# A two-layer decoder trunk on one core: the filler matmuls in TensorE's gaps set to zero

**Trace summary.** How to read it: one execution, slowest core, us unless ns; L and a number is a source line. 1 busy time by engine, 2 the same in 40 slices (tenths; PEclk the granted TensorE clock), 3 DMA queues, 4 the chain that set the end, 5 groups by cost and what they waited for, 6 DMA issues and landing times.

```text
span 735.7 us, 10933 instructions
## 1 busy us (share of the span) xinstructions
PE 688.6 (94%) x4542; PEld 394.0 (54%) x4542; DVE 254.8 (35%) x709; ACT 166.4 (23%) x356; POOL 69.2 (9%) x56
## 2 busy tenths in 40 slices
PE   7999897989789999997999899999999989999996
PEld 4464454545533343334888689876654654333332
DVE  2127676424521122003344855433352532111101
ACT  2011534331102121112321542120121201221110
POOL 0001112000110000000000331110321011000000
PEclk9999999899989999999899999999999999999999
DMA  8979333003549999999106060060014649999971
GB/s 297 298 205 389 128 113 114 1 1 118 198 137 394 395 395 395 393 393 386 55 1 229 1 229 3 3 211 20 1 51 179 233 139 334 392 397 395 393 286 60
DMA packets 77026, 153.80 MB, mean 209 GB/s; under 512 B 13488, under 2 KB 15152, under 8 KB 76848
## 3 DMA queue, kind: packets, MB, share of 16 engines
q1 hardware_dynamic: 74096, 142.60, 53.7%
q0 software_dynamic: 2880, 10.49, 3.8%
HBM read 149.94 MB, written 3.15 MB: 208 GB/s over the span
## 4 chain that ended last, share of the span: by engine, by line
PE 75%; DMA 11%; DVE 6%; ACT 4%; issue 2%; SPq 1%; POOL 0%; DVEq 0%; ACTq 0%; POOLq 0%
PE bank L660 14%; PE bank L1068 11%; PE bank L1852 9%; DMA ring<-in_w_expert_in 7%; PE bank L683 6%; PE bank L645 6%; PE bank L1124 4%; PE bank L1190 4%; PE bank L1214 4%; PE bank L2017 4%; PE bank L637 2%; ACT work L1757 2%; DMA token_rows<-work 2%; DMA work<-token_rows,slot_token 1%; DMA ring<-in_w_in_even 1%
## 5 line engine op out<-in xcount | busy, mean ns | idle before, releaser
L660 PE MATMUL bank<-ring,work 128*64 128x512 f32 x512 | 114.9, 602 | 6.7 <-DMA ring<-in_w_expert_in 3.0
L1068 PE MATMUL bank<-hT,ring 128*128 128x256 f32 x384 | 90.7, 392 | 2.5 <-DVE work L1401 2.5
L660 PEld LDWEIGHTS bank<-ring,work 128*64 128x64 f32 x512 | 39.1, 139 | 80.3 <-issue 80.3
L1068 PEld LDWEIGHTS bank<-hT,ring 128*128 128x128 f32 x384 | 73.2, 195 | 14.2 <-DVE work L1401 3.4
L1852 PE MATMUL bank<-ring,hT 128*128 128x512 f32 (+1 forms) x192 | 78.6, 564 | 1.5 <-DMA ring<-in_w_in_even 1.5
L867 DVE TENSOR_TENSOR work<-work,bank 128x256 f32<-128x256 f32 x16 | 6.7, 422 | 201.7 <-ACT work L458 201.7
L683 PE MATMUL bank<-ring,work 128*64 128x512 f32 x256 | 58.5, 599 | 1.4 <-ACT work L460 1.4
L645 PE MATMUL bank<-work 128*128 128x512 f32 x128 | 57.8, 595 | 1.4 <-ACT work L464 1.4
L1852 PEld LDWEIGHTS bank<-ring,hT 128*128 128x128 f32 x192 | 35.7, 190 | 37.0 <-issue 35.3
L371 POOL TENSOR_TENSOR rstd<-rstd,const 128x1 f32<-128x1 f32 (+5 forms) x12 | 18.6, 1548 | 273.1 <-DVE rstd L361 265.2
L464 ACT ACTIVATE work<-bank 128x512 f32<-128x512 f32 x32 | 19.1, 597 | 88.0 <-PE bank L683 88.0
(11 more groups left out here) (310 smaller groups left out, 804.4 us busy)
## 6 DMA issues: line engine op xcount, KB each, us to landing
ring<-in_w_expert_in SPq DMA_DIRECT2D x32, 2048.0 KB, 18.8
ring<-in_w_expert_out SPq DMA_DIRECT2D x16, 2048.0 KB, 19.1
ring<-in_w_in_odd SPq DMA_DIRECT2D x8, 2048.0 KB, 19.6
ring<-in_w_in_even SPq DMA_DIRECT2D x5, 2048.0 KB, 10.5
ring<-in_w_out_even SPq DMA_DIRECT2D x2, 2048.0 KB, 15.9
ring<-in_w_out_odd SPq DMA_DIRECT2D x2, 2048.0 KB, 8.4
token_rows<-work POOLq DMA_DIRECT2D x4, 512.0 KB, 4.3
const<-in_tables SPq DMA_DIRECT2D x1, 1135.0 KB, 10.4
```

The costliest lines, as they stand in the source:

```text
L660: done = pe.matmul(bank[2][halves[e], :], picked[:, kt, halves[e]], by_k(slots[e])[:, kt, :], start=(kt == 0), stop=(kt == KT - 1))
L1068: last = pe.matmul(bank[b % 2][:, 0:T], by_k(n % SLOTS)[:, k, p * P:(p + 1) * P], hT[:, k, :], start=(k == 0), stop=(k == KT - 1))
```

**Timings so far.**

| what | before |
|---|---|
| time, median of 3 runs | 742.86 us (739.28 to 743.45) |
| the profiled execution's own time | 737.51 us |
| its span | 735.7 us |
| TensorE busy | 688.6 us (94%), 4542 matmuls |
| mean granted TensorE clock | 0.981 |
| granted clock at 196-202, 202-205, 205-210, 210-215 us (router of layer 0) | 1.00, 0.59, 0.56, 1.00 |
| granted clock at 337-342, 342-346, 346-349 us (norm of layer 1) | 0.71, 0.94, 1.00 |
| granted clock at 349-354, 354-358, 358-364, 364-370 us (start of the odd mixer) | 0.87, 0.50, 0.87, 1.00 |
| granted clock at 590-600, 600-604 us (router of layer 1) | 0.83, 1.00 |
| 16 products of line 1068, later in the odd mixer | 3.72 us |
| 32 input products of a later pair (line 660) | 7.04 us |
| bytes moved at 604-608 us and at 681-690 us | 0 and 387 GB/s |
| share of the chain that ended last | PE 75%, DMA 11%, DVE 6%, ACT 4% |

**Computes.**

```python
def reference(x, ...):
    for layer in range(2):
        h = rms_norm(x, norm_mix[layer])
        x = x + (even_mixer(h, ...) if layer == 0 else odd_mixer(h, ...))
        h = rms_norm(x, norm_ffn[layer])
        x = x + hierarchical_moe(h, ...)
    return x

def hierarchical_moe(h, ...):          # 256 tokens, width 1024, 16 experts in 4 groups
    g_sel = argmax(xt @ w_rg + b_rg)                 # one group for a token
    e_in = (xt @ w_re + b_re)[token, g_sel]
    top_v, top_i = top_k(e_in, 2)                    # two experts in it
    w_top = softmax(top_v) * p_group
    gu = einsum('nd,edf->nef', xt, w_ein)            # 1024 -> 2 x 256
    act = silu(gu[..., :256]) * gu[..., 256:] * gates
    return einsum('nef,efd->nd', act, w_eout)        # 256 -> 1024
```

**Change tried.** The four counts of filler matmuls become zero, so that the helper writes nothing; every wait and every other instruction stays. Five calls go from 50 + 2 x (20 + 4 + 34) = 166 matmuls to none. The eight zero-writing matmuls ahead of the router (they clear the banks of the sums) stay.

```diff
-        WARM = {"mix norm": 50, "router": 20, "places": 4, "rows": 34}
+        WARM = {"mix norm": 0, "router": 0, "places": 0, "rows": 0}
 
         def keep_warm(pe, n, b):
             for _ in range(n):
                 pe.matmul(bank[b][:, 0:256], zeros, finite, start=True, stop=True)
```

**Estimate beforehand.** The prediction took TensorE to wait for other engines at the gaps and to be the path behind each. Its terms, 2.6 + 1.0 + 0.5 + 5, made about +9 us, 742.9 to 752 us, range 746 to 757 us.

**Effect.** About level: a run takes 0.48% more time than it did.

| | before | after |
|---|---|---|
| time, median | 740.13 us (20 runs, 733.49 to 746.29) | 742.49 us (20 runs, 740.33 to 749.73) |
| ratio of the times | 1 | 1.0048, interval 1.0025 to 1.0071 |
| profiled execution, its span | 737.51 us, 735.7 us | 744.43 us, 742.6 us |
| mean granted clock in the profiled execution | 0.981 | 0.949 |

A forecast was written before the change was run, and what follows sets the result against it.

The forecast's parts named there:

- Fillers cost the path nothing, and their removal buys nothing: At the gaps: TensorE idles behind each filler anyway, 0.37 us at the norm, 0.80 us at layer 1's rows; no time gained.
- First pair of layer 1: Layer 1's turned rows and input product: without the filler they run slow as in layer 0, +2.6 us to the end.
- Rank and slot matmuls of both routers: Small matmuls in the routers of both layers: they go cold too, an estimated +0.5 us each.
- Layer 0, +0.5 us: Layer 0's first pair: already cold with the fillers in place, so little is added, +0.5 us.
- The mixer's norm, +5 us: Norm's 16 transposes and line 1040's 128 tiny matmuls: at most double, +6.8 us, partly hidden, so +5; 48 products add nothing.
- The strongest way to the other side: Behind the gaps: tiny matmuls restore the clock at once, second pair's loads hide the rest, 742 us; within 0.5% given 0.10.

**Why the prediction was wrong.**

The forecast was +9 us, to 752 us, from four terms (first pair of layer 1 2.6, small matmuls of the routers 1.0, layer 0 0.5, the mixer's norm 5); measured were +3.6 us (ratio 1.0048, interval 1.0025 to 1.0071) and a median of 742.49 us, outside the range of 746 to 757. The direction and the clock as the cause held. Two terms failed: the norm's was more than twice too large, and that of the small router matmuls has no place on the path.

**The main cause** of the slower kernel is TensorE's clock behind the gaps. With no fillers it stands at the lower level, 1.2 GHz, when the norm's transposes and layer 1's first pair of experts begin (granted clock 0.50 at 348 to 352 and at 604 to 608 us). What shows it: with all 166 fillers left in but 2 columns wide instead of 256, the kernel took 741.89 against 739.24 us, ratio 1.0048, the same loss, and layer 1's first input product 8.81 us instead of 7.09. The other way round, 22 more fillers in layer 0, where the clock had fallen in the kernel before too, sped that layer's product up from 8.85 to 7.09 us, while the same 22 made 2 columns wide left it at 8.61. What the loss splits into is read from traces alone, since dropping one set of fillers at a time gave 1.0013 (interval 0.9978 to 1.0048) and 1.0006 (0.9964 to 1.0047), too near to zero to tell.

**Fillers cost the path nothing, and their removal buys nothing.** This held in the traces of before and after: TensorE then waits 7.40 us at the norm instead of 0.37, for data that come no sooner. It does not hold in every run. With the fillers of the norm alone left in, the 50 matmuls began at the lower level, took 8.39 us instead of 7.24 and held the transposes up by 0.6 us.

**First pair of layer 1, +2.6 us.** The trace of after has it: from the router to the first output product 26.45 instead of 23.97 us, +2.48. But the step took one trace of before for every run. In four traces with all three fillers of layer 1's router the stretch took 23.97, 22.76, 23.88 and 26.84 us, mean 24.36; in three without them or with narrow ones 26.45, 26.69 and 26.61, mean 26.58. In one of four the fillers did not save the clock. The mean gain that was lost is 2.2 us.

**Rank and slot matmuls of both routers, +1.0 us.** This step failed: it put small matmuls on the path, at +0.5 us for each router with no row behind the figure. They did slow down (line 571: 1.48 instead of 0.89 us in layer 0), but from line 558 to the turned rows layer 1 took 12.48 us before (585.72 to 598.20) and 12.55 after (590.48 to 603.03). The gather of the rows waits both for the slots and for the storing of the normed tokens, and in before the storing was the later one. The chains of work that ended last show the hand-over, before first, after second:

```profile
587.13 5.53 DMA token_rows<-work
...
593.43 4.72 DMA work<-token_rows,slot_token
```

```profile
596.27 1.49 PE bank L571 x16
...
597.85 0.18 DVE slot_token L807
598.02 0.49 issue
598.51 4.47 DMA work<-token_rows,slot_token
```

The slack of the slots was eaten, the gather began 0.3 us later after line 558 (8.03 against 7.71 us), and took 4.47 instead of 4.72 us. Other traces say the same: the stretch from line 558 to the turned rows of layer 1 took 11.27 to 13.04 us in four with all fillers there (mean 12.3) and 12.06 to 12.68 us in three without or with narrow ones (mean 12.4).

**Layer 0, +0.5 us.** Right in kind: the stretch took 26.51 us before and 26.32 after. With the same fillers it was 26.51 and 27.04 us (mean 26.8), without or with narrow ones 26.32, 25.96, 27.79 and 27.68 (mean 26.9): +0.2 us. The forecast read this pair as slow because the filler ends before the rows come, which is so, but not because the rows come late: in before they came 12.54 us behind line 558 in layer 0 and 12.48 us in layer 1. What differed was the last filler, which ran wholly at the upper level in layer 0 and ended early (3.88 us), and partly at the lower in layer 1 (5.33 us).

**The mixer's norm, +5 us.** This term was mis-sized the most. In four traces with fillers ahead of it the stretch from the first transpose to the end of the 48 products took 20.77, 22.29, 20.81 and 20.74 us, mean 21.2; in four without or with narrow ones 24.07, 22.42, 22.44 and 24.44, mean 23.3: +2.2 us. Even that favours the fillers. Two of the four are kernels with 22 more matmuls in layer 0, which lack a stop of 3 us ahead of the norm, so that their filler runs at the upper level; and the 22.29 us leave out the 0.6 us for which the filler held the transposes up. Counted from line 704, the matmul ahead of the gap, and in kernels with that stop alone, it is 28.55 and 30.70 us with fillers and 31.87, 30.10, 30.12 and 32.24 us without or with narrow ones, means 29.6 and 31.1: +1.5 us.

Two things were wrong in the term. The tiny matmuls of line 1040 were taken to run near full clock and to nearly double without fillers. In before they were at the lower level from 353 us on (granted clock 0.86 at 352 to 353 us, 0.50 at 353 to 354), and took 4.79 us; all at the lower level (0.50 at 354 to 360 us of after) they took 7.00 us, not 9.6. That was so in two traces; in the two where the transposes had already brought the clock back they took 5.30 and 5.36. And the 48 products, for which nothing was to be added, got shorter. With fillers the clock falls before the tiny matmuls are done (0.50 still at 354 to 358 us) and the products pay for it, 12.99 us; without them the low stretch comes earlier and more of it is over by then, 12.25 us. Over four traces each it is 12.55 to 13.39 us with fillers and 12.25 to 12.62 without. Between the traces of before and after the stretch grew by 3.3 us: 1.8 up to the start of line 1040, 2.2 in the tiny matmuls, and 0.7 less in the products. The kernel pays for one low stretch there in either case, and the fillers in part only move it.

Summed by the means of these stretches the loss is 2.2 + 0.2 + 1.5 = 3.9 us, against the measured 3.6 us (interval 1.9 to 5.3). With two to four traces on a side, which scatter by 0.5 to 4 us in a stretch, the split is an estimate, and that the sum comes so near is in part luck.

**The strongest way to the other side**, that the real work brings the clock back at once and later loads hide the rest, was half right: the real work does bring the clock back by itself, by the end of the transposes in two of four traces. Nothing hides the loss of layer 1, as the ring stands still until the first product is through: from the first output product to the end of the span it is 126.0 us before and 125.7 after.

The Trainium skill, page "TensorE: Matmul & The Clock Gate", section "What's actually happening", says that the watch on TensorE's activity, which sets the clock, is free-running and not tied to the kernel, so that the number of slow matmuls changes from run to run. The traces agree, though they are of four kernels that differ elsewhere: layer 1's product behind the same fillers took 7.09 us in three traces and 8.68 us in a fourth. The same page, section "Terms", puts the penalty at the throttled time times the share of the clock that is missing. By it the median granted clock, 0.974 in 35 runs of before and 0.956 in the 20 of after, would be worth an estimated 13.4 us (0.044 x 742.49 less 0.026 x 740.13, since with two levels alone the loss is one minus the mean granted clock). The measured loss is 3.6 us, and the measurement decides: TensorE was idle in part of that time, as at 342 to 348 us of after, with a granted clock of 0.50 and no matmul.

**What to carry to other kernels.**

Price a filler by the work right behind its gap, over several traces: one trace of each kernel put this change at 6.9 us, twenty runs at 3.6 us. Before putting a low stretch behind a gap down as a new loss, look whether the old kernel pays for one a few microseconds later, for then it only moves. A filler has to do real work, and it is sure to help only where it reaches up to the moment at which the awaited data come: in layer 0 it ended 2.5 us early and bought nothing, and 22 more matmuls made that input product 1.8 us shorter. A filler that ends early is a matter of luck: behind idle times of 0.80, 1.19 and 2.31 us layer 1's product was fast and behind 2.96 us slow, and layer 0's was slow behind 1.11 and 1.87 us. A filler that itself starts at the lower level can overrun the data and cost time: by 0.6 us at the norm and by 0.9 us in layer 1's router, where the last filler stood alone.

**What the runs showed that was not expected.**

- TensorE stood still for 2.97 to 3.08 us behind the last scatter of layer 0, before line 704, with no wait that the profile shows, in the six kernels that lack the 22 extra matmuls. With 22 more matmuls some 130 us earlier it was gone, whether they were 256 or 2 columns wide; the narrow ones made the kernel 0.9965 of before (0.9935 to 0.9995), the wide ones 0.9937 (0.9892 to 0.9981). That the gap hangs on the instructions of the program is shown; by what mechanism is not.
- The granted clock differs between runs of one program, 0.963 to 0.988 in 35 runs of before, and the time goes with it: 734.97 us at 0.985, 746.28 us at 0.963. Between programs it does not: after ran 740.33 us at 0.956, faster than that run of before at 0.963, since a low clock in an idle gap costs nothing.
- Much of the scatter between single traces has nothing to do with the fillers. The first matmul of layer 0's router, ahead of the first filler, starts at 189.1 to 195.2 us in the eight traces, a spread of 6.1 us, more than the whole effect of the change.
